# A gated DeltaNet encoder block: the triangular inverse with VectorE block turns and one 32x32 product for each join

## The chip, the cores and the metric

One Trainium2 chip, 8 cores (two dies of four). Each core computes 64 of the 512 tokens of the output, and all cores run one program. The metric is device time in microseconds of the slowest core, from launch to end. Times inside a profiled execution count from the first instruction of the core shown.

## The reference

One encoder block over 512 tokens of width 1024 in float32. Cut to what matters here:

```python
qkv = silu(dwconv_centred(n @ w_qkv, conv_qkv))          # q, k, v: 4 heads of 128
kb = k * beta[..., None]                                  # by chunk of 64 tokens, by head
a = where(strict, kb @ k.T * decay, 0.0)                  # 64 x 64, strictly lower triangular
t_inv = triangular_solve(eye + a, eye)                    # (I + A)^-1
u = t_inv @ (v * beta[..., None])
w = t_inv @ (kb * exp(g)[..., None])
# scan over chunks: state = decayed state + k^T (u - w @ state), both directions
```

Around it stand a gated convolution branch, output projections, a squared-ReLU feed-forward layer of width 4096, a per-layer embedding gate and a last RMSNorm. The inverse of `eye + a` is what the change touches.

## The kernel before, in words

Every core projects keys and values for all tokens (eight tiles `("kv", i, k)`, each of eight steps of six matmuls, L717 to L719) and computes the chunk maps and the scan for all chunks; queries, gates, output projections and the feed-forward layer are for its own 64 tokens only.

**The order is written out by hand.** `make_schedule` (from L184) builds one list, `SCHEDULE`. Every engine walks that list in order and runs its own part of a step if it has one, so each engine's queue has the same order of steps, and semaphores join the queues. The serial work (key products `kk`, `grow`, `join`, `cross`, `maps`, `links`, `base` and `step`) is put down one by one, and `fill(n)` puts n dense units behind each: first projection steps, then the jobs of `JOBS`, whose weights are streamed. Jobs in order: q with c, b with x, z, then wa, ga, gd, pp (gates), wd and wo (output projections), f1 and f2 (feed-forward), pg. A job's result is copied by ScalarE (`evac`), turned by TensorE (`turn`) and taken on by `finish`; GpSimd makes the gated convolution `ya` in the `finish` of the job with b and x (L1799 to L1808), and the first unit of wa needs it.

**The projection.** Each weight tile is split into a high and a low part (ScalarE L1116, VectorE L551, step `split`). PSUM holds two tiles; VectorE's normalisation (L1372) frees one. In `kv_conv` ScalarE makes the centre tap (L1122), VectorE the two others (L1375, L1376), ScalarE the SiLU (L1124); then TensorE turns the tile (`tokens`, L748).

**The inverse.** There are 20 sets of 64 x 64 (16 of the scan, 4 of the own chunk in the other direction) in two groups of ten, whose products go to one PSUM bank each. The inverse X is grown by doubling diagonal blocks. X is kept "compact": up to blocks of 32 it is nonzero only in its diagonal 32 x 32 quarters, so 32 columns hold it. Level l masks A (`level_masked`, L594, 128 x 1280) and makes `n_wide`. `grow(g, l)` multiplies it by X (`chunks`, L785, 64 x 64 tiles), and VectorE adds the identity: G (`g_c`, L1523). `join(g, l)` makes X G with a widened X^T (`tri_x`) as weights, and the new X^T = G^T X^T with a widened G (`g_wide`, two VectorE operations at L1528): two products. ScalarE copies X (L1164), X^T widened (L1167, twice) and X^T compact (L1168). Level 0 is a product of the mask with the identity; `first_inverse` (L1508, L1510) makes the first X^T. `cross` and `cross2` make the part from 32 to 64; `cross2` (L826) works in 32 x 32 tiles already, each of which writes its neighbour's quarter. ScalarE's `decayed_keys` (L1177, 16 copies) and VectorE's `scan_columns` stand in the same queues.

**The weight stream.** SyncE loads slabs of 1,024 KB in the order of `LOADS`, each into one of 14 slots, when the slot is free: five of `ring_a`, six of `ring_b` (after the last projection step), two of `ring_c` (after the third links step and the own queries, L639 on) and one of `a_wide` (after scan step 4). A slot given back by a job is free when its units have run. `FREE_FROM` (L297 to L308) assigns slots by the order in `SCHEDULE`, so that moving a step can move a slab to another slot.

The steps of one join, before:

```python
chunks(g, g, sets_of(tri_x, g), sets_of(g_c, g)).then_inc(join_s[g], 1)
pe.wait_ge(gwide_s[g], l)
chunks(g, 2, lambda rows, i: g_wide[g][rows, i, :], sets_of(xt_c, g)).then_inc(join_s[g], 1)
```

## Time and profile before

| | us |
|---|---|
| median of 3 runs (341.85 to 342.52) | 342.51 |
| the profiled execution | 340.41 |
| its span on the slowest core, core 1 | 338.6 |
| span of the fastest core, core 3 | 334.9 |
| TensorE busy (matmuls) | 299.6 |
| VectorE busy | 127.9 |
| ScalarE busy | 103.2 |
| GpSimd busy | 20.3 |
| moved from HBM | 73.77 MB |

TensorE is busy 88% of the span, but the share is a mean over stages with different limits, and the ends of matmuls are modelled. PE is TensorE, PEld its weight loads, DVE VectorE, ACT ScalarE, POOL GpSimd and SPq SyncE's queue, which issues the transfers. "PEclk" is the share of 2.4 GHz that TensorE was granted.

### The profile page before, as it was taken

The page shows a single profiled execution, that of the slowest core. Times are in us where ns is not written, and L with a number is a line of the kernel's source. Part 1 is how long each engine was busy: PE and PEld are TensorE (multiplying, and loading weights), DVE is VectorE, ACT ScalarE, POOL GpSimd, SP SyncE. Part 2 cuts the span into 40 slices and gives each one's busy share as a digit, 9 for nine tenths or more (in the row PEclk, how much of TensorE's full clock was granted, in tenths as well). Part 3 has the DMA queues.
Part 4 walks back from the last instruction along what each step waited for, and adds up shares of the span by engine and source line. Part 5 has one row for each costly group of instructions (what it writes and reads, how often), then busy time and mean ns, then how long its engine had stood idle before and what let it go on. Part 6 is the DMA issues. An engine that isn't in the chain of part 4 may idle for free.

```text
span 338.6 us, 6516 instructions; the slowest of 8 cores (334.9 to 338.6 us)
## 1 busy us (share of the span) xinstructions
PE 299.6 (88%) x2842; PEld 185.6 (55%) x2842; DVE 127.9 (38%) x272; ACT 103.2 (30%) x229; POOL 20.3 (6%) x26
## 2 busy tenths in 40 slices
PE   0479999959999899999889899969799999999773
PEld 0459998859999564744636455634333333333222
DVE  0894658687864524314322733132201000000222
ACT  2941479805624222461502122320011111000141
POOL 0670003000000100000310000000000000000000
PEclk9998999978999999999969999989888888888685
DMA  7999030030030399977930799999999999999900
GB/s 158 312 340 335 17 127 1 2 124 2 2 128 2 105 301 320 342 274 237 292 129 0 253 296 322 340 341 308 316 320 331 324 343 343 350 345 350 327 5 31
DMA packets 13195, 74.43 MB, mean 220 GB/s; under 512 B 1264, under 2 KB 3952, under 8 KB 4720
## 3 DMA queue, kind: packets, MB, share of 16 engines
q1 hardware_dynamic: 13168, 74.03, 65.7%
q8 instruction: 22, 0.36, 0.4%
q14 instruction: 5, 0.04, 0.0%
HBM read 73.77 MB, written 0.26 MB: 219 GB/s over the span
## 4 chain that ended last, share of the span: by engine, by line
PE 75%; DVE 12%; ACT 6%; issue 3%; DMA 2%; SPq 0%; DVEq 0%; ACTq 0%
PE dense L1003 38%; PE extra L785 10%; PE dense L717 4%; DVE n_lo L1344 3%; PE dense L718 3%; PE dense L719 3%; PE extra L858 3%; DMA xn<-x_in 2%; PE extra L902 2%; PE dense L1044 2%; PE dense L1019 2%; PE extra L832 1%; PE extra L730 1%; PE extra L892 1%; DVE a_wide L1571 1%
## 5 line engine op out<-in xcount | busy, mean ns | idle before, releaser
L717 PE MATMUL dense<-n_hi,kv_hi 128*128 128x264 f32 x128 | 42.5, 332 | 15.8 <-DVE kv_lo L551 13.2
L718 PE MATMUL dense<-n_lo,kv_hi 128*128 128x264 f32 x128 | 38.4, 300 | 0.0
L719 PE MATMUL dense<-n_hi,kv_lo 128*128 128x264 f32 x128 | 38.3, 299 | 0.0
L717 PEld LDWEIGHTS dense<-n_hi,kv_hi 128*128 128x128 f32 x128 | 26.0, 203 | 18.1 <-DVE kv_lo L551 13.8
L1003 PE MATMUL dense<-ring_b,k_t 128*64 128x512 f32 x80 | 27.6, 737 | 1.0 <-issue 1.0
L718 PEld LDWEIGHTS dense<-n_lo,kv_hi 128*128 128x128 f32 x128 | 26.3, 205 | 0.3 <-issue 0.2
L719 PEld LDWEIGHTS dense<-n_hi,kv_lo 128*128 128x128 f32 x128 | 26.1, 204 | 0.0
L1003 PE MATMUL dense<-ring_a,k_t 128*64 128x512 f32 x72 | 22.2, 699 | 1.0 <-issue 1.0
L1003 PE MATMUL dense<-ring_b,k_tok 128*64 128x512 f32 x56 | 21.6, 700 | 0.0
L1003 PE MATMUL dense<-ring_a,n_own 128*64 128x512 f32 x72 | 20.9, 613 | 0.0
L1003 PE MATMUL dense<-ring_b,n_own 128*64 128x512 f32 x72 | 20.6, 611 | 0.0
L1258 ACT ACTIVATE conv_t<-dense 128x512 f32<-128x512 f32 x7 | 4.2, 600 | 52.0 <-PE dense L1003 48.0
L1690 DVE TENSOR_TENSOR h_t<-h_t,dense 128x256 f32<-128x256 f32 x4 | 1.7, 418 | 41.2 <-PE dense L1044 41.2
L1344 DVE SCALAR_TENSOR_TENSOR n_lo<-xn,cols,n_hi 128x528 fp32r<-128x528 f32 x8 | 12.1, 1559 | 9.4 <-ACT n_hi L1097 9.4
L785 PEld LDWEIGHTS extra<-ring_c,a_wide 64*64 64x64 f32 x376 | 12.5, 135 | 2.9 <-issue 2.5
L1003 PEld LDWEIGHTS dense<-ring_a,k_t 128*64 128x64 f32 x72 | 6.6, 155 | 13.3 <-issue 13.3
L1003 PEld LDWEIGHTS dense<-ring_b,k_t 128*64 128x64 f32 x80 | 7.9, 164 | 10.8 <-issue 10.8
L785 PE MATMUL extra<-ring_c,a_wide 64*64 64x32 f32 x376 | 13.5, 220 | 0.0
L1122 ACT ACTIVATE conv_t<-sq_x,cols 128x512 f32<-128x512 f32 x8 | 5.8, 723 | 25.2 <-DVE sq_x L1372 25.2
L1003 PE MATMUL dense<-ring_a,k_tok 128*64 128x512 f32 x40 | 13.0, 699 | 0.0
L551 DVE TENSOR_TENSOR kv_lo<-ring_a,kv_hi 128x1024 fp32r<-128x1024 f32 x8 | 10.7, 1341 | 5.7 <-ACT kv_hi L1116 5.7
L1523 DVE TENSOR_TENSOR ring_c<-extra,ident 128x320 f32<-128x320 f32 x10 | 4.8, 487 | 20.5 <-PE extra L785 20.5
(307 smaller groups left out, 499.3 us busy)
## 6 DMA issues: line engine op xcount, KB each, us to landing
ring_b<-stream SPq DMA_DIRECT2D x29, 1024.0 KB, 13.4
ring_a<-stream SPq DMA_DIRECT2D x28, 1024.0 KB, 13.1
ring_c<-stream SPq DMA_DIRECT2D x6, 1024.0 KB, 10.2
a_wide<-stream SPq DMA_DIRECT2D x3, 1024.0 KB, 14.6
xn<-x_in SPq DMA_DIRECT2D x4, 528.0 KB, 9.7
ring_a<-stream SPq DMA_DIRECT2D x2, 512.0 KB, 9.5
masks<-masks_in SPq DMA_DIRECT2D x1, 800.0 KB, 12.0
h_t<-x_own SPq DMA_DIRECT2D x1, 256.0 KB, 12.7
```

The source lines that it names most:

```text
L551: return eng.tensor_tensor(lo, kv_weights(i), hi.bitcast(F32), ALU.subtract)
L717: mm(o, kv_hi[:, i % 2, w], n_hi[:, k, t], start=first_k, stop=False)
L718: mm(o, kv_hi[:, i % 2, w], n_lo[:, k, t], start=False, stop=False)
L719: last = mm(o, kv_lo[:, i % 2, w], n_hi[:, k, t], start=False, stop=last_k)
L785: last = mm(compact_bank(at)[half(e), i, :], lhs(half(e), i), rhs(half(e), i), start=True, stop=True)
L858: last = mm(at_head(at, half(e))(h), lhs[half(e), b * H + h, :], rhs[half(e), b, h, :], start=True, stop=True)
L902: last = mm(step_bank(n, h), step_map[n][:, h, :], states[(n - 1) % 2][:, h, :], start=False, stop=h % 2 == 1)
L1003: last = mm(dense[half(e), j % 2, :], x, weights(*at), start=k == 0, stop=last_unit)
L1019: last = mm(dense[n * HALO_M:(n + 1) * HALO_M, j % 2, :], halo_t[:, k, :], slab(s)[:, at * PW:(at + 1) * PW], start=r == 0, stop=last_r)
L1044: last = nc.tensor.transpose(turned(j)[:, i * P:(i + 1) * P], src, ident)
L1122: A(conv_chunks(i), kv_chunks(i, 1), ACT.Copy, scale=conv_tap(i, 1)).then_inc(tap_s, 1)
L1344: V.scalar_tensor_tensor(n_lo[:, k, :], xn[:, k, :], gain(k), n_hi[:, k, :].bitcast(F32), ALU.mult, ALU.subtract).then_inc(nlo_s, 1)
```

## The change

The first growth product is dropped: the first X^T is the level-0 mask folded to 32 columns plus the identity, made by VectorE, and VectorE turns its 32 x 32 blocks to get X. Each join keeps one product, X G, as 32 x 32 tiles with X^T as it is; X^T for the next level comes from VectorE turning X in 32 x 32 blocks. G is not widened any more, and the widened X^T is made once, by ScalarE, after the last join. `blocks` is the former loop of `cross2`. `kv_norm` becomes a step of its own, ahead of `kv_conv`. The split of tile 6, the seed and the first level mask, and the key lengths now stand ahead of tile 4's `kv_conv` in the list, twelve dense units follow instead of four, and the second group is followed by one unit instead of two.

```diff
@@ -168,15 +168,15 @@
     units = [("kv", i, k) for k in range(KD)]
-    ahead = [("split", i + 1)] if 0 < i < KV_TILES - 1 else []
+    ahead = [("split", i + 1)] if 0 < i < KV_TILES - 1 and i != H + 1 else []
     early = [("tokens", i - 2)] if i >= H + 2 else []
     late = [("tokens", i - 1)] if 2 < i <= H else []
-    return [*units[:2], *ahead, *early, *units[2:7], *late, *units[7:], ("kv_conv", i)]
-
-
-
-
-START_FILL, INVERSE_FILL, MAPS_FILL, SCAN_FILL = 4, 2, 1, 2
+    return [*units[:2], *ahead, *early, *units[2:7], *late, *units[7:], ("kv_norm", i), ("kv_conv", i)]
+
+
+
+
+START_FILL, INVERSE_FILL, MAPS_FILL, SCAN_FILL = 12, (2, 1), 1, 2
 OWN_MAPS = NB
@@ -185,16 +185,16 @@
     s = [("squares", 0), ("split", 0), ("squares", 1), ("squares", 2), ("squares", 3), ("split", 1)]
-    beside = {1: {1: [("sums",)], 5: [("norm",), ("kv_conv", 0), ("own_norm",)], 7: [("small", 0), ("small", 1)]},
+    beside = {1: {1: [("sums",)], 5: [("norm",), ("kv_norm", 0), ("kv_conv", 0), ("own_norm",)], 7: [("small", 0), ("small", 1)]},
               2: {k: [("small", k + 2)] for k in range(KD - 2)},
...
         if i == 0:
-            steps.pop()
+            del steps[-2:]
         if i == 2:
-            steps[-1:] = [("gates_in",), ("kv_conv", i), ("log_decays",)]
+            steps[-2:] = [("gates_in",), ("kv_norm", i), ("kv_conv", i), ("log_decays",)]
         for st in steps:
@@ -224,24 +224,27 @@
             s.append(dense.pop(0))
-    upto(("kv", H, KD - 2))
     upto(("tokens", H - 1))
-    s += [("kk", 0), ("kk", 1), ("key_factors",), ("make_k", 0), ("make_k", 1), ("seed",), ("level", 1)]
+    s += [("kk", 0), ("kk", 1)]
+    upto(("kv", H, KD - 1))
+    s += [("key_factors",), ("make_k", 0), ("make_k", 1)]
+    upto(("kv_norm", H))
+    s += [("split", H + 2), ("seed",), ("level", 1), ("key_lengths",)]
     fill(START_FILL)
-    for l in range(GROW):
-        for what in ("grow", "join") if l else ("grow",):
+    for l in range(1, GROW):
+        for what in ("grow", "join"):
             for g in range(GROUPS):
                 s.append((what, g, l))
-                fill(INVERSE_FILL)
-            if what == "grow" and l:
+                fill(INVERSE_FILL[g])
+            if what == "grow":
                 s.append(("level", l + 1))
-            if what == "grow" and l < 2:
-                s += [("scan_columns",)] if l else [("first_inverse",), ("key_lengths",)]
+                if l == 1:
+                    s.append(("scan_columns",))
     s.append(("decayed_keys",))
...
             s.append((what, g))
-            fill(INVERSE_FILL)
+            fill(INVERSE_FILL[g])
     upto(("tokens", KV_TILES - 1))
@@ -785,33 +787,27 @@
                 return last
+            def blocks(g, lhs, rhs, turn=0):
+
+                for i in range(g * GS, (g + 1) * GS):
+                    for t in range(4) if i < NB * H else (2, 3):
+                        last = mm(compact_bank(g)[quarter(t ^ turn), i - g * GS, :], lhs[quarter(t), i, :],
+                                  rhs[quarter(t), i, :], start=True, stop=True)
+                return last
+
             def sets_of(m, g):
...
             def grow(g, l):
-                if l == 0:
-                    pe.wait_ge(seed_s, 1)
-                    pe.wait_ge(ident32_s, 1)
-                    chunks(g, g, sets_of(n_wide[0], g), lambda rows, i: ident32[rows, :]).then_inc(gap_s[g], 1)
-                    return
                 pe.wait_ge(n_s, l)
...
                 pe.wait_ge(gev_s[g], l)
-                if l == 1:
-                    pe.wait_ge(seed_s, 3)
-                    pe.wait_ge(kcopy_s, H)
-                else:
+                if l > 1:
                     pe.wait_ge(xt_s[g], l - 1)
-                chunks(g, g, sets_of(tri_x, g), sets_of(g_c, g)).then_inc(join_s[g], 1)
-                pe.wait_ge(gwide_s[g], l)
-                if g == 1:
-                    pe.wait_ge(xt_s[0], l)
-                elif l > 1:
-                    pe.wait_ge(xt_s[1], l - 1)
-                chunks(g, 2, lambda rows, i: g_wide[g][rows, i, :], sets_of(xt_c, g)).then_inc(join_s[g], 1)
+                blocks(g, xt_c, g_c).then_inc(join_s[g], 1)
             def cross(g):
@@ -821,11 +817,7 @@
                 pe.wait_ge(xt_s[g], GROW - 1)
-                for i in range(g * GS, (g + 1) * GS):
-                    for t in range(4) if i < NB * H else (2, 3):
-                        last = mm(compact_bank(g)[quarter(t ^ 1), i - g * GS, :], g_c[quarter(t), i, :],
-                                  xt_c[quarter(t), i, :], start=True, stop=True)
-                last.then_inc(gap_s[g], 1)
+                blocks(g, g_c, xt_c, turn=1).then_inc(gap_s[g], 1)
             def four(o, lhs, rhs, start=True, stop=True):
@@ -1160,18 +1152,19 @@
             def join(g, l):
-                act.wait_ge(join_s[g], 2 * l - 1)
+                act.wait_ge(join_s[g], l)
                 A(of_group(x_c, g), compact_bank(g), ACT.Copy).then_inc(x_s[g], 1)
-                act.wait_ge(join_s[g], 2 * l)
-                for h in range(2):
-                    A(of_group(tri_x, g)[:, :, quarter(h)], compact_bank(2), ACT.Copy, scale=in_half[h])
-                A(of_group(xt_c, g), compact_bank(2), ACT.Copy).then_inc(xt_s[g], 1)
+                if l == GROW - 1:
+                    act.wait_ge(xt_s[g], l)
+                    for h in range(2):
+                        last = A(of_group(tri_x, g)[:, :, quarter(h)], of_group(xt_c, g), ACT.Copy, scale=in_half[h])
+                    last.then_inc(tri_s[g], 1)
             def decayed_keys():
...
                 act.wait_ge(kcopy_s, H)
-                act.wait_ge(join_s[1], 2 * (GROW - 1))
+                act.wait_ge(join_s[1], GROW - 1)
                 for b in range(NB):
@@ -1367,9 +1360,11 @@
                 last.then_inc(nown_s, 1)
-            def kv_conv(i):
+            def kv_norm(i):
                 dve.wait_ge(kv_s, i + 1)
                 V.tensor_tensor(in_banks(kv_normed(i)), kv_psum(i), in_banks(rs[:, 0, :]), ALU.mult).then_inc(kvn_s, 1)
+
+            def kv_conv(i):
                 dve.wait_ge(tap_s, i + 1)
@@ -1500,42 +1495,39 @@
                 dve.wait_ge(dsum_s, GROUPS)
-                level_masked(V, 0).then_inc(seed_s, 1)
-
-            def first_inverse():
-
+                link(level_masked(V, 0))
+                link(V.tensor_tensor(xt_c, n_wide[0][:, :, quarter(0)], n_wide[0][:, :, quarter(1)], ALU.add))
+                dve.wait_ge(ident32_s, 1)
+                V.tensor_tensor(xt_c, xt_c, ident32[:].unsqueeze(1).broadcast_to([P, SH, Q]), ALU.add).then_inc(seed_s, 1)
                 dve.wait_ge(seed_s, 1)
-                V.tensor_tensor(tri_x, n_wide[0], fold.unsqueeze(1).broadcast_to([P, SH, C]), ALU.add).then_inc(seed_s, 1)
-                dve.wait_ge(seed_s, 2)
-                V.tensor_tensor(xt_c, tri_x[:, :, quarter(0)], tri_x[:, :, quarter(1)], ALU.add).then_inc(seed_s, 1)
+                for g in range(GROUPS):
+                    turn_blocks(of_group(x_c, g), of_group(xt_c, g)).then_inc(x_s[g], 1)
+
+            def turn_blocks(to, src):
+                return V.transpose(to.rearrange("p i n -> p (i n)"), src.rearrange("p i n -> p (i n)"))
+
+            def join(g, l):
+
+                dve.wait_ge(x_s[g], l + 1)
+                turn_blocks(of_group(xt_c, g), of_group(x_c, g)).then_inc(xt_s[g], 1)
             def level(l):
-                if l == 2:
-                    dve.wait_ge(seed_s, 3)
                 level_masked(V, l).then_inc(n_s, 1)
             def grow(g, l):
-                dve.wait_ge(gap_s[g], l + 1)
-                if l == 0 and g == 0:
-                    dve.wait_ge(ident32_s, 1)
-                eye = ident32[:].unsqueeze(1).broadcast_to([P, GS, Q])
-                V.tensor_tensor(of_group(g_c if l else x_c, g), compact_bank(g), eye, ALU.add)\
-                    .then_inc(gev_s[g] if l else x_s[g], 1)
-                if l:
-                    dve.wait_ge(gev_s[g], l)
-                    for h in range(2):
-                        last = V.tensor_scalar(g_wide[g][:, :, quarter(h)], of_group(g_c, g), in_half[h], None, ALU.mult)
-                    last.then_inc(gwide_s[g], 1)
+                dve.wait_ge(gap_s[g], l)
+                V.tensor_tensor(of_group(g_c, g), compact_bank(g), ident32[:].unsqueeze(1).broadcast_to([P, GS, Q]), ALU.add)\
+                    .then_inc(gev_s[g], 1)
             def cross(g):
+                dve.wait_ge(gap_s[g], GROW)
+                V.tensor_copy(of_group(g_c, g), compact_bank(g)).then_inc(gev_s[g], 1)
+
+            def cross2(g):
+
                 dve.wait_ge(gap_s[g], GROW + 1)
-                V.tensor_copy(of_group(g_c, g), compact_bank(g)).then_inc(gev_s[g], 1)
-
-            def cross2(g):
-
-                dve.wait_ge(gap_s[g], GROW + 2)
-                dve.wait_ge(xt_s[g], GROW - 1)
+                dve.wait_ge(tri_s[g], 1)
                 tri = of_group(tri_x, g)
```

## Rows read from the trace of the kernel before

**Rows 1.** TensorE in order of time, core 1: start us, duration us, instructions merged.

```profile
66.65 0.39 PE L717 MATMUL dense<-n_hi,kv_hi 128*128 128x264 f32 x1
...
67.48 0.28 PE L717 MATMUL dense<-n_hi,kv_hi 128*128 128x264 f32 x1
...
73.36 2.35 PE L785 MATMUL extra<-ident,yx 64*64 64x32 f32 x40 [3.53 <-DVE yx L594]
...
151.77 0.89 PE L826 MATMUL extra<-ring_c 32*32 32x32 f32 x80
...
152.58 1.08 PE L1003 MATMUL dense<-ring_b,n_own 128*64 128x512 f32 x4
...
191.14 1.16 PE L874 MATMUL extra<-k_tok,ring_c 64*128 64x128 f32 x16
```

**Rows 2.** Waits of TensorE, core 1: total us, times, longest us.

```profile
PE extra L748 <- DVE v_tok L1384: 1.2, 1, 1.2
...
PE extra L832 <- DVE own_x L1638: 2.0, 1, 2.0
```

**Rows 3.** The chain of work that ended last: start us, duration us, what.

```profile
81.77 1.28 PE extra L785 x40
...
88.11 2.45 PE extra L785 x80
...
164.64 1.90 PE extra L858 x32
...
168.43 2.10 issue
```

**Rows 4.** Stretches: us, busy by engine (PE, PEld, DVE, ACT, POOL), PEclk, DMA share, GB/s.

```profile
72.00:79.00 7.00, 5.64 (x60) 5.34 (x62) 4.83 (x5) 3.31 (x4) 0.00 (x0) 0.51 0.01 2
...
171.00:178.00 7.00, 7.00 (x32) 3.07 (x30) 0.69 (x1) 0.00 (x0) 0.00 (x0) 0.51 0.30 122
...
229.00:238.00 9.00, 8.25 (x50) 3.99 (x48) 2.14 (x4) 0.60 (x1) 0.00 (x0) 0.99 0.91 295
...
238.00:311.00 73.00, 71.29 (x281) 23.68 (x278) 5.76 (x14) 6.66 (x12) 0.00 (x0) 0.81 0.99 336
...
323.00:328.00 5.00, 5.00 (x24) 1.57 (x20) 0.80 (x5) 1.69 (x3) 0.00 (x0) 0.81 0.00 0
```

**Rows 5.** SyncE's queue in order of time: the first issue into ring_c.

```profile
192.34 1.52 SPq L654 DMA_DIRECT2D ring_c<-stream  x2
```

**Rows 6.** Waits of TensorE on core 2, 280 to 325 us.

```profile
PE dense L1003 <- DMA ring_a<-stream: 3.4, 2, 1.8
```

**Rows 7.** VectorE's groups by shape, 60 to 150 us: busy us, mean ns.

```profile
L594 DVE TENSOR_TENSOR yx<-ring_c,masks 128x1280 f32<-128x1280 f32 x3 | 4.5, 1484 | 0.0
...
L1376 DVE SCALAR_TENSOR_TENSOR conv_t<-sq_x,cols,conv_t 128x512 f32<-128x512 f32 x5 | 3.8, 751 | 0.2
...
L551 DVE TENSOR_TENSOR kv_lo<-ring_a,kv_hi 128x1024 fp32r<-128x1024 f32 x3 | 3.7, 1224 | 2.2 <-ACT kv_hi L1116 2.2
...
L1372 DVE TENSOR_TENSOR sq_x<-dense,rs 128x528 f32<-128x528 f32 x4 | 2.8, 701 | 0.0
...
L1510 DVE TENSOR_TENSOR ring_c<-z_wide 128x640 f32<-128x640 f32 x1 | 0.8, 825 | 0.0
...
L1528 DVE TENSOR_SCALAR yx<-ring_c,masks 128x320 f32<-128x320 f32 x8 | 2.7, 383 | 0.1
...
L1449 DVE TENSOR_SCALAR k_cols<-k_cols 128x16 f32<-128x16 f32 x1 | 0.2, 175 | 0.0
```

**Rows 8.** GpSimd in order of time, 162 to 171 us.

```profile
165.96 1.30 POOL L1799 TENSOR_TENSOR ya<-bx,cols 128x256 f32<-128x256 f32 x2 [51.44 <-DVE bx L1678]
...
169.63 0.79 POOL L1808 TENSOR_TENSOR ya<-ya,ple 128x256 f32<-128x256 f32 x1
```

**Rows 9.** VectorE in order of time: the last masked keys.

```profile
70.37 1.42 DVE L1498 TENSOR_TENSOR ring_c<-ring_c,minus_c 128x512 f32<-128x512 f32 x2
```

**Rows 10.** ScalarE in order of time: one SiLU and the wait before it.

```profile
77.69 0.63 ACT L1124 ACTIVATE conv_t<-conv_t 128x512 f32<-128x512 f32 x1 [0.31 <-DVE conv_t L1376]
```

More of the change, by code:

```diff
@@ L414, in encoder_block @@
         n_wide = [by_set(lin[:, 0:A_N]) for lin in (yx_lin, a_lin)]
-        g_wide = [lin[:, A_N:A_N + GS * C].rearrange("p (i n) -> p i n", i=GS) for lin in (a_lin, yx_lin)]
         tri_x = by_set(z_lin[:, 0:A_N])
@@ L469, in encoder_block @@
         by_group = lambda name: [sem(f"{name}{g}") for g in range(GROUPS)]
-        kk_s, gap_s, gev_s, gwide_s, join_s, x_s, xt_s = (by_group(n) for n in (
-            "kk_done", "gap_done", "gap_copied", "gap_widened", "x_joined", "x_made", "xt_made"))
+        kk_s, gap_s, gev_s, join_s, x_s, xt_s, tri_s = (by_group(n) for n in (
+            "kk_done", "gap_done", "gap_copied", "x_joined", "x_made", "x_turned", "xt_widened"))
         ident32_s, seed_s, n_s, krun_s = (sem(n) for n in (
@@ L1531, in cross @@
+                V.tensor_tensor(of_group(g_c, g), compact_bank(g), ident32[:].unsqueeze(1).broadcast_to([P, GS, Q]), ALU.add)\
+                    .then_inc(gev_s[g], 1)
             def cross(g):
-                dve.wait_ge(gap_s[g], GROW + 1)
+                dve.wait_ge(gap_s[g], GROW)
                 V.tensor_copy(of_group(g_c, g), compact_bank(g)).then_inc(gev_s[g], 1)
             def cross2(g):
-                dve.wait_ge(gap_s[g], GROW + 2)
-                dve.wait_ge(xt_s[g], GROW - 1)
+                dve.wait_ge(gap_s[g], GROW + 1)
@@ L1741, in final @@
                         .then_inc(done_s, 1)
-            parts = {"squares": squares, "norm": norm, "own_norm": own_norm, "split": split, "kv_conv": kv_conv,
-                     "tokens": tokens, "gates_in": gates_in, "log_decays": log_decays,
+            parts = {"squares": squares, "norm": norm, "own_norm": own_norm, "split": split, "kv_norm": kv_norm,
+                     "kv_conv": kv_conv, "tokens": tokens, "gates_in": gates_in, "log_decays": log_decays,
                      "key_factors": key_factors, "key_lengths": key_lengths, "scan_columns": scan_columns, "spread": spread,
                      "decay": decay, "kk": kk, "make_k": make_k,
-                     "seed": seed, "first_inverse": first_inverse, "level": level, "grow": grow, "cross": cross, "cross2": cross2, "maps": maps,
+                     "seed": seed, "level": level, "grow": grow, "join": join, "cross": cross, "cross2": cross2, "maps": maps,
                      "links": links, "base": base, "step": state_made, "own_qk": own_qk_, "rows": rows, "own_q": own_q_,
```

## The prediction

> **What bounds the kernel now.** I read the stretches first, then the chain of waits, then TensorE in order of time, then the queues that start transfers. The run has two parts with different limits.
>
> From the last key product to the chunk maps (66 to 168 us) TensorE has work without a break, apart from one wait of 3.53 us for the first growth level's mask and one of 1.2 us for a token turn [rows 1, 2]. Read there that each join step lasts 2.45 us and each growth product 1.28 us, one after another between projection steps of 0.83 us (66.65 to 67.48) [rows 1, 3]. The first wait also costs clock: it was granted 0.51 (the 1.2 GHz level) from 72 to 79 us, and TensorE was busy 5.64 us of that, so about 5.64 x 0.49 = 2.8 us were lost on top [rows 4].
>
> The back part belongs to the weight stream. SyncE waits for the third links step before it loads the two slots of ring_c; that step starts at 191.14 and the issue is at 192.34 [rows 1, 5]. From there 40 slabs are left, and transfers run until about 323 us: 336 GB/s at a share of 0.99, nothing after 323 [rows 4]. A slab (1,024 KB) takes 1.049 MB / 336 GB/s = 3.12 us. Core 2, which does not run at the 0.81 of core 1's long stretch, waits for slabs in the second feed-forward job [rows 4, 6]. So work saved ahead of the third links step counts as far as it brings that step forward; work saved behind it mostly turns into waiting for slabs.
>
> **The change part by part.** First, what comes ahead of the third links step.
>
> (a) The first growth product goes for both groups: at full clock 2 x 1.28 = 2.6 us [rows 3]. (b) Each join keeps one product, in 32x32 tiles. The trace has that form already in the last step, 80 records from 151.77 to 152.58, so 0.81 us [rows 1]; eight joins save 8 x (2.45 - 0.81) = 13.1 us. The second group is taken alike. (c) The wait at 69.8 us goes with the product that waited: 3.5 + 2.8 = 6.3 us. (d) The 1.2 us wait for the token turn goes: the value tile before it is evacuated earlier against TensorE, because VectorE loses two widening operations of 0.38 us per join and no longer stands behind them [rows 2, 7].
>
> (e) Before the first gated job TensorE waits 2.10 us, and half clock follows from 171 to 178 us (7.00 x 0.49 = 3.4 us) [rows 3, 4]. It waits for GpSimd, which needs 165.96 to 170.42, 4.5 us, after the b and x turns [rows 8]. Then the order around it is unit, maps, unit, own scores; ScalarE copies the maps' results ahead of the b copy. After the change the turns stand behind the own-query step, where ScalarE is free, and ahead of a unit, a maps step, a unit and a links step: 1.0 + 1.9 + 1.0 + 1.2 = 5.1 us against 4.5 us plus about 0.7 us to start [rows 1, 3]. I take all 5.5 us as saved; if half a microsecond is missing it may all come back, a rival below.
>
> (f) Six dense steps of about 1.0 us (five units, one turn) that now stand ahead of the third links step move behind it: 6.1 us [rows 1].
>
> Sum: 2.6 + 13.1 + 6.3 + 1.2 + 5.5 + 6.1 = 34.8 us earlier.
>
> Now what is added. **The fourth tile's turn will wait.** After the key products TensorE has eleven projection steps to that turn and gets there at 66.65 + 11 x 0.83 = 75.8 us. The turn needs the tile's convolution, which VectorE now does last: after the masked keys (done 70.37 + 1.42 = 71.8 [rows 9]) come the norm 0.70, the weight split 1.22, the level-0 mask 1.48, two additions 2 x 0.82, two block turns, the level-1 mask 1.48, four small steps 0.7 and two taps 1.50 [rows 7]. A block turn (128x320) is not in this trace. Bounds: 0.38 us, the widening of the same shape, and 0.82 us, an addition twice as wide; I take 0.4, the row of its own size [rows 7]. The convolution ends at 71.8 + 8.7 + 0.8 = 81.3, the SiLU about 0.31 + 0.63 later [rows 10], so at 82.3: a wait of 6.5 us, in which VectorE is the cover that is gone. The clock will fall again; I take 2.8 us as for the old wait, between 0 and 3.4. The Trainium skill (VectorE: DVE Perf Modes, The three transpose paths) lists 311 ns for a 128x128 bf16 block turn; scaled by columns that is an estimate of 0.78 us here, and the sum would lose another 0.8 us; no row of this trace shows it.
>
> The split of tile 6 is ready at 71.8 + 0.70 + 1.22 = 73.7 for a step due at 74.1, so it hides. The eight later block turns stand on VectorE beside products and give back 8 x (2 x 0.38) us of widening; they cost nothing while a growth product, a join or dense steps of the other group run, and at most 8 x 0.8 us otherwise. ScalarE loses three copies in each of six joins. It now makes the 16 decayed keys ahead of the q copies, which holds VectorE's q taps and the second cross copy for some 5 us; TensorE has eight steps there, so nothing is lost by my count. Small waits for copies at the second growth, the second maps and the first links step: 0.8 us. Added: 6.5 + 2.8 + 0.8 = 10.1 us.
>
> The third links step comes 34.8 - 10.1 = 24.7 us earlier. **But two more slabs are left behind it**: fewer dense jobs are done by then, the wd slabs now take ring_c's slots, and 42 slabs follow instead of 40: 2 x 3.12 = 6.2 us. The stretch 229 to 238 moved 295 GB/s instead of 336 while SyncE waited for wd's slots [rows 4]; they come free earlier against the stream, 9 x (1 - 295/336) = 1.1 us back. The stream ends 24.7 - 6.2 + 1.1 = 19.6 us earlier. TensorE's lead at the end of wd is 24.7 - 6.1 + 2.0 (the wait for the o norm, now covered by six units [rows 2]) = 20.6 us, so it does not bind.
>
> The profiled execution took 340.41 us (span 338.6): 340.4 - 19.6 = 320.8. The median of the three runs shown is 2.1 us above it, so I forecast 342.5 - 19.6 = 322.9 us.
>
> **The rivals.** A: the wait for GpSimd stays, with its half clock. The margin in (e) is about zero, which speaks for it; the freed ScalarE queue speaks against. It stands ahead of the third links step: gain 19.6 - 5.5 = 14.1, so 328.4 us. Chance 0.20.
>
> B: VectorE becomes the bound between 82 and 105 us. For it: taps, split, token copy, masks and the scan columns all queue ahead of the growth additions that the joins wait for. Against: the widening pairs, 2 x 0.38 us a join, are gone from it. If each join waits 1 us, 8 us go: 330.9 us. Chance 0.13.
>
> C: the four row tiles of a 32x32 join write one bank and run one after another. Then 80 records cost 80 x 1.28 / 40 = 2.56 us, the joins lose 8 x 1.75 = 14.0 us of their saving, and 336.9 us result. The row at 151.77 (0.81 us for 80) speaks against it; there each tile writes its neighbour's quarter, now its own. Chance 0.03. The Trainium skill (TensorEngine Tiling (Array Packing), Gotcha 1: PSUM Pressure) says that row tiles cannot use one bank at once; that row disagrees already.
>
> D, slower: the block turn is slow in 4-byte data. Two stand on the path to the fourth turn and eight between a join and the next. At 0.4 + t each the cost is 10 x t; from t = 2.0 us it eats the whole gain. At 3 us each it would be 26 us: 349 us. No VectorE row of this width lasts over 0.5 us, so 0.04.
>
> E: the stream binds less than I say (half clock shorter, block turns hidden, slots free sooner) and the gain reaches 24 us: 318.5 us. Chance 0.07.
>
> **How the numbers follow.** My forecast has the remaining 0.53; its own range, with the clock loss and the block turn at their bounds, is 320 to 326 us. Differences under 0.2% (0.7 us) are about what a measurement of this kernel cannot tell from none. The range 317 to 332 takes in E, A and B and leaves out C and D and the tail of B. Faster holds the forecast, A, B, C and E: 0.95 after 0.01 for the case that A and C meet and use up the gain (19.6 - 5.5 - 14.0 = 0.1 us); slower is D, 0.04.
>
> **What would show it.** Right: no ident products; joins of about 0.8 us; a TensorE wait of 5 to 8 us near 76 us that VectorE's convolution and then ScalarE ends, with half clock after it; block turns near 0.4 us; no wait for GpSimd before the first gated job; the first ring_c issue near 167 to 168 us; transfers ending near 303 us; slab waits late on core 1. Wrong: joins still over 2 us (C), block turns over 2 us (D), or a ring_c issue after 175 us with waits between 85 and 165 us (A, B).

## The result and the profile after

The changed kernel takes 331.87 us (median of 4 runs, 330.05 to 334.20), the kernel before 342.51 us in the same session: a ratio of 0.968 (95% interval 0.960 to 0.976). The gain is 10.6 us; 19.6 were forecast. The profiled execution took 334.2 us (span 332.4 on its slowest core, against 338.6 before).

First the view of the cores (span, mean granted clock). They were 334.9 to 338.6 us before; now they differ by 9 us, so something acts on each core by itself.

```profile
core 1: 323.5 us, clock 0.953
core 5: 332.4 us, clock 0.934
```

TensorE in order of time, on core 1 (a quick one) and core 5 (the slowest); columns as in rows 1, in brackets the idle time ahead and what ended it:

```profile
core 1 of [0, 1, 2, 3, 4, 5, 6, 7], span 323.5 us
...
81.10 0.69 PE L750 MATMUL extra<-masks,conv_t 128*128 128x128 f32 x2 [6.74 <-ACT conv_t L1116]
...
115.77 0.42 PE L787 MATMUL extra<-ring_c,yx 64*64 64x32 f32 x8
118.48 0.75 PE L787 MATMUL extra<-ring_c,yx 64*64 64x32 f32 x19 [2.29 <-issue]
...
128.79 0.64 PE L995 MATMUL dense<-ring_a,n_own 128*64 128x512 f32 x1 [1.61 <-ACT conv_t L1251]
...
133.33 0.88 PE L787 MATMUL extra<-ring_c,a_wide 64*64 64x32 f32 x22 [0.95 <-issue]
...
core 5 of [0, 1, 2, 3, 4, 5, 6, 7], span 332.4 us
...
102.16 0.89 PE L794 MATMUL extra<-ring_c 32*32 32x32 f32 x80
102.98 0.39 PE L719 MATMUL dense<-n_hi,kv_hi 128*128 128x264 f32 x1
...
118.16 0.42 PE L787 MATMUL extra<-ring_c,yx 64*64 64x32 f32 x8
120.82 1.64 PE L787 MATMUL extra<-ring_c,yx 64*64 64x32 f32 x32 [2.24 <-issue]
...
135.78 0.77 PE L787 MATMUL extra<-ring_c,a_wide 64*64 64x32 f32 x18
139.51 1.49 PE L787 MATMUL extra<-ring_c,a_wide 64*64 64x32 f32 x22 [2.97 <-issue]
```

Read three things. A join (L794, answering to the joins of rows 3) takes 102.16 to 102.98, 0.82 us instead of 2.45 (core 5). The fourth turn (L750) waits 6.74 us, in place of the mask wait of rows 1. And inside the growth step of level 4 (L787, 115 to 123 us; called the fifth growth step below, since levels count from 0) TensorE stops in the first group, after 8 of its 40 matmul records, on all eight cores, for 1.84 to 3.38 us, released by "issue": nothing that the profile shows. The first cross step stops so too on some cores, 0 to 2.97 us, after 18 of 40. The remaining wait, 1.61 to 1.65 us on every core (L995), is for ScalarE.

The windows (columns as in rows 4; the first four are core 1's, the others core 5's) give the clock behind these waits:

```profile
core 1: us, PE busy (x) PEld busy (x) DVE busy (x) ACT busy (x) POOL busy (x), PEclk, DMA share, GB/s
78.00:85.00 7.00, 3.90 (x22) 3.67 (x24) 4.36 (x11) 2.92 (x4) 0.00 (x0) 0.51 0.01 2
119.00:122.40 3.40, 3.40 (x27) 1.60 (x25) 0.49 (x1) 0.00 (x0) 0.00 (x0) 0.50 0.97 320
136.10:139.50 3.40, 3.40 (x26) 1.18 (x22) 1.57 (x5) 1.85 (x7) 0.00 (x0) 0.50 0.28 108
309.20:320.00 10.80, 5.88 (x34) 3.31 (x34) 3.50 (x15) 5.01 (x12) 0.00 (x0) 0.86 0.00 0
...
121.20:124.60 3.40, 3.40 (x31) 1.89 (x29) 0.49 (x1) 0.00 (x0) 0.00 (x0) 0.50 0.99 325
131.40:134.90 3.50, 3.30 (x70) 1.63 (x72) 0.00 (x0) 0.69 (x3) 0.00 (x0) 0.51 0.99 330
138.30:148.50 10.20, 8.99 (x67) 6.07 (x68) 2.79 (x7) 4.74 (x16) 0.00 (x0) 0.50 0.25 103
240.00:310.00 70.00, 58.74 (x258) 19.12 (x254) 3.55 (x9) 5.34 (x9) 0.00 (x0) 0.98 0.99 339
318.20:323.00 4.80, 3.76 (x18) 1.27 (x18) 1.18 (x6) 2.67 (x6) 0.00 (x0) 1.00 0.00 0
```

SyncE's issues into ring_c on core 1, then on core 5 (answering to rows 5, 192.34 before):

```profile
175.02 0.80 SPq L656 DMA_DIRECT2D ring_c<-stream  x2
...
183.93 0.80 SPq L656 DMA_DIRECT2D ring_c<-stream  x2
```

On the eight cores they come at 174.8 to 183.9 us (190.8 to 192.3 before). From there 42 slabs take 134.2 us on both cores (the last lands at 309.2 and 318.2), and 14 us follow.

**The account.** On core 1 the waits that nobody forecast are 2.29 + 1.61 + 0.95 = 4.85 us, and the clock behind them 2 x 3.40 x 0.50 = 3.4: together 8.3 of the forecast lead of 24.7. 16.4 are left, and 17.3 with the 0.9 us that the half clock at the fourth turn cost less than forecast (1.9 for 2.8, see below); 192.34 - 175.02 is 17.3. On core 5 the waits are 2.24 + 0.27 (in a join) + 1.62 + 2.97 = 7.1, the clock 3.40 x 0.50 + 3.30 x 0.49 + 8.99 x 0.50 = 7.8, and it comes out of the fourth turn's wait 83.58 - 81.10 = 2.5 us behind core 1: 24.7 - 7.1 - 7.8 - 2.5 = 7.3; measured 8.4. The slowest of eight cores sets the time, so what counts is the core that lost most.

**A suspect.** The profile page's list of DMA queues has a queue "instruction": 22 packets of 16 KB. Where are they on core 5? Two windows of the DMA view (packets by queue):

```profile
DMA packets 351, 2.61 MB, mean 307 GB/s; under 512 B 32, under 2 KB 32, under 8 KB 32
## 3 DMA queue, kind: packets, MB, share of 16 engines
q1 hardware_dynamic: 351, 2.61, 98.9%
...
DMA packets 83, 0.58 MB, mean 291 GB/s; under 512 B 13, under 2 KB 13, under 8 KB 13
## 3 DMA queue, kind: packets, MB, share of 16 engines
q1 hardware_dynamic: 82, 0.57, 98.0%
q8 instruction: 1, 0.02, 2.8%
```

From 109.5 to 118 us, while four to seven slabs are under way, there is none; one comes between 118 and 120 (118.60 to 119.51 in the trace), when TensorE has just stopped (118.58), and it goes on 1.3 us after its end. On all eight cores TensorE goes on 1.0 to 1.5 us after the end of such a packet. And counting all of TensorE's records from the start (matmuls, weight loads, and the semaphore waits that the trace has), it stops at record 2,747 on every core, and elsewhere at 3,003, 3,260 and 3,516: 256 or 257 apart. Below, such a place is called a border. So the theory: TensorE's program comes in pieces of 256 instructions over the DMA engines that carry the slabs; while slabs queue a piece is late; the new join uses up pieces faster. The rival: the wait belongs to the step (a bank, a tile form, a hidden semaphore).

### The profile page after: what moved, and what is told of

Same layout as the page of the kernel before. It is cut to its first block, busy times and chain, and to the rows that moved or that the text cites. A ratio compares the mean times of both kernels' runs of the same rounds, so it can differ in the third digit from the quotient of the medians.

```text
span 332.4 us, 6334 instructions; the slowest of 8 cores (323.2 to 332.4 us)
## 1 busy us (share of the span) xinstructions
PE 277.4 (83%) x2770; PEld 171.0 (51%) x2770; DVE 124.6 (37%) x264; ACT 96.7 (29%) x210; POOL 20.4 (6%) x26
## 4 chain that ended last, share of the span: by engine, by line
PE 54%; DMA 20%; DVE 13%; ACT 7%; issue 4%; SPq 1%; DVEq 0%; ACTq 0%
PE dense L995 22%; DMA ring_b<-stream 10%; DMA ring_c<-stream 8%; PE extra L787 4%; PE dense L719 4%; DMA xn<-x_in 3%; PE extra L794 3%; PE dense L720 3%; PE dense L721 3%; DVE n_lo L1337 3%; PE extra L850 2%; PE extra L894 2%; PE dense L1011 1%; PE extra L824 1%; PE extra L732 1%
## 5 line engine op out<-in xcount | busy, mean ns | idle before, releaser
L719 PE MATMUL dense<-n_hi,kv_hi 128*128 128x264 f32 x128 | 42.8, 335 | 14.9 <-DVE kv_lo L553 12.5
L995 PE MATMUL dense<-ring_b,k_t 128*64 128x512 f32 x88 | 26.3, 597 | 2.0 <-issue 1.0
L995 PE MATMUL dense<-ring_a,n_own 128*64 128x512 f32 x72 | 24.0, 682 | 1.6 <-ACT conv_t L1251 1.6
L995 PE MATMUL dense<-ring_a,k_t 128*64 128x512 f32 x72 | 24.8, 595 | 0.6 <-issue 0.6
L995 PE MATMUL dense<-ring_b,n_own 128*64 128x512 f32 x72 | 23.3, 649 | 0.0
L995 PE MATMUL dense<-ring_b,k_tok 128*64 128x512 f32 x56 | 19.0, 597 | 4.6 <-DMA ring_b<-stream 4.6
L995 PE MATMUL dense<-ring_a,k_tok 128*64 128x512 f32 x48 | 19.6, 600 | 2.2 <-DMA ring_a<-stream 2.2
L995 PEld LDWEIGHTS dense<-ring_a,k_t 128*64 128x64 f32 x72 | 7.8, 137 | 12.9 <-issue 12.9
L1337 DVE SCALAR_TENSOR_TENSOR n_lo<-xn,cols,n_hi 128x528 fp32r<-128x528 f32 x8 | 10.6, 1368 | 8.5 <-ACT n_hi L1089 8.5
L995 PEld LDWEIGHTS dense<-ring_b,k_tok 128*64 128x64 f32 x56 | 5.5, 137 | 14.9 <-issue 7.7
L995 PEld LDWEIGHTS dense<-ring_b,k_t 128*64 128x64 f32 x88 | 8.1, 137 | 9.9 <-issue 8.0
L787 PEld LDWEIGHTS extra<-ring_c,a_wide 64*64 64x64 f32 x216 | 8.9, 153 | 6.8 <-issue 6.5
L1156 ACT ACTIVATE ring_c<-extra 128x320 f32<-128x320 f32 x8 | 3.5, 435 | 30.3 <-PE extra L794 30.3
L787 PE MATMUL extra<-ring_c,a_wide 64*64 64x32 f32 x216 | 9.7, 236 | 3.0 <-issue 3.0
```

Of the source, the lines that this page charges most:

```text
L719: mm(o, kv_hi[:, i % 2, w], n_hi[:, k, t], start=first_k, stop=False)
L787: last = mm(compact_bank(at)[half(e), i, :], lhs(half(e), i), rhs(half(e), i), start=True, stop=True)
L995: last = mm(dense[half(e), j % 2, :], x, weights(*at), start=k == 0, stop=last_unit)
L1156: A(of_group(x_c, g), compact_bank(g), ACT.Copy).then_inc(x_s[g], 1)
L1337: V.scalar_tensor_tensor(n_lo[:, k, :], xn[:, k, :], gain(k), n_hi[:, k, :].bitcast(F32), ALU.mult, ALU.subtract).then_inc(nlo_s, 1)
```

## The experiments

Ratios are to the kernel before, timed beside each run; the changed kernel's is 0.968. The kernel before took 342.5 to 346.2 us in these sessions, so compare ratios and not microseconds. Runs are numbered as they ran.

### Is it the supply of instructions?

**Run 1, two slabs under way** (SyncE paces the loads from ring_b to ring_c):

```diff
-            for s in LOADS[SLOTS_A:]:
-                load(s)
+            for n in range(SLOTS_A, len(LOADS)):
+                if first_b + 2 <= n < first_c:
+                    wait_slab(sp, LOADS[n - 2])
+                load(LOADS[n])
```

> One edit: from the third ring_b slab to the slab before ring_c, SyncE starts a slab only when the slab two before it has landed, so two slabs (2 MB) are under way instead of six to ten. The order of every engine is unchanged. Theory (TensorE runs out of instructions: its program comes in 16 KB pieces over the same DMA engines, and a piece stands behind the queued slabs): the waits with no releaser at the fifth growth step of group 0 (1.84 to 3.38 us on the eight cores) and in the first cross step (0 to 2.97 us) fall below 0.3 us, the instruction transfer that now starts at 116 to 120 us starts 3 us or more earlier relative to the growth step, the half clock behind these waits goes, the first ring_c issue comes at 168 to 173 us on every core instead of 175 to 184, and the time is 322 to 327 us. Rival (the wait is inside TensorE, a hidden semaphore, a tile or bank conflict): the waits stay at these steps at 2 to 3 us, and the time is 331 to 335 us, since slabs start later.

332.91 us, 0.963 (0.956 to 0.970). Core 0:

```profile
122.58 0.60 PE L791 MATMUL extra<-ring_c,yx 64*64 64x32 f32 x15 [2.00 <-issue]
```

The waits stayed, 2.0 to 2.7 us on five cores, 1.96, 1.09 and 0.31 on the others, and on six cores the instruction packets were as late as before. That is what the rival said; but two queued slabs may hold a packet up as long as six, so it decides little.

**Run 5, no slab under way** (ring_b held until the fifth growth step):

```diff
                 if by == "kv":
                     sp.wait_ge(kv_s, KV_TILES)
+                    sp.wait_ge(gap_s[0], GROW - 1)
```

> One edit: SyncE holds all six ring_b slabs back until the fifth growth step of group 0 is done, so that no slab is under way between the landing of the last key/value slab (91 to 97 us) and that step. If the instruction pieces are late because they stand behind slabs on the DMA engines, the piece that starts at 116 to 120 us now starts 4 us or more earlier against TensorE's progress and the wait with no releaser in that step, 1.84 to 3.38 us on the eight cores, falls below 0.3 us on all of them; the same wait may come back at a later step, where the slabs now run, and TensorE may wait for the first b and x slabs up to 8 us. If the piece is asked for late by TensorE's own sequencer whatever the DMA engines do, the wait stays at that step, at 2 to 3 us. Time is not the question here: 328 to 338 us.

332.31 us, 0.965 (0.961 to 0.970). Core 5, first the DMA view of 112 to 120 us, then TensorE:

```profile
DMA packets 2, 0.03 MB, mean 4 GB/s; under 512 B 0, under 2 KB 0, under 8 KB 0
## 3 DMA queue, kind: packets, MB, share of 16 engines
q8 instruction: 2, 0.03, 1.7%
```

```profile
116.56 1.35 PE L788 MATMUL extra<-ring_c,yx 64*64 64x32 f32 x40
...
128.32 0.77 PE L788 MATMUL extra<-ring_c,a_wide 64*64 64x32 f32 x18
132.06 0.88 PE L788 MATMUL extra<-ring_c,a_wide 64*64 64x32 f32 x22 [2.97 <-issue]
```

Alone on the engines, the packet starts 3.4 to 3.9 us ahead of record 2,747 (it was -1.0 to 0.3), and the step runs its 40 records without a stop on all eight cores. Once the slabs run, TensorE stops at the next borders, in the cross step (0.5 to 3.0 us on seven cores) and at record 3,772 in the first maps step (1.1 to 2.6 us on all). So the wait is the packet's, and slabs on the engines make it late; the time stays because the stop only moves.

**Run 6, one slab under way** (as run 1, with 1 in place of 2):

> As the paced run, but one slab under way instead of two, from the second ring_b slab up to ring_c. If the delay of an instruction piece grows with the bytes queued ahead of it, it falls from 4 to 5 us (six slabs, and two slabs alike) to under 3 us, the wait in the fifth growth step of group 0 falls below 1 us on most cores, and the time is 326 to 331 us unless TensorE then waits for slabs of the b and x job (then 330 to 336). If it does not depend on the queue, the wait stays at 2 to 3 us on most cores, as with two slabs under way.

342.21 us, 0.994 (0.990 to 0.997). In the growth step six cores wait under 0.6 us or not at all, two 0.8 and 0.9; in the first maps step six cores wait 0.6 to 1.1. Core 0, which stops at neither, windows and the third links step (L870):

```profile
110.00:150.00 40.00, 37.99 (x789) 21.11 (x786) 15.52 (x30) 14.69 (x43) 0.00 (x0) 1.00 0.58 205
150.00:182.00 32.00, 31.50 (x266) 19.42 (x268) 14.27 (x41) 6.36 (x18) 4.02 (x6) 1.00 0.60 205
```

```profile
166.59 1.16 PE L870 MATMUL extra<-k_tok,ring_c 64*128 64x128 f32 x16
```

With the packets nearly on time the clock stays full from 110 to 150 us on all eight cores, and on core 0 the third links step starts at 166.6 us; the forecast was 191.1 - 24.7 = 166.4 (173.7 on core 0 of the changed kernel). Core 0 is the best of them: on the eight cores it starts at 166.6 to 173.4, against 173.6 to 182.7 in the changed kernel. The time was outside what I expected: a slab at a time takes 5 us (3.2 in the stream), so SyncE's own queue reaches ring_c only at 181.6 us on core 0. What TensorE won, the stream lost.

**Runs 7 and 9, a whole piece, then half a piece, of throwaway instructions** ahead of the fourth turn (64 in run 7, 32 in run 9; the same edit otherwise):

```diff
+                if i == H:
+                    pe.wait_ge(kcopy_s, H)
+                    for _ in range(64):
+                        mm(extra[0:Q, 3, 0:Q], ident[0:Q, 0:Q], ident[0:Q, 0:Q], start=True, stop=True)
                 pe.wait_ge(silu_s, i + 1)
```

> 64 throwaway 32x32 products, 128 instructions, stand ahead of the fourth tile's turn, where TensorE waits 6.7 us anyway; the turn overwrites their bank. TensorE's program comes in pieces of 256 instructions, so every later border between pieces now falls 128 instructions earlier in the work. If the wait is one for a piece, it leaves the fifth growth step of group 0 and falls in the work up to 128 instructions earlier (in the unit or the second group's join just ahead), and the wait in the first cross step moves as well. If it belongs to the step (its bank, its tiles, a mask, a copy), it stays inside the growth step at 2 to 3 us.

The premise was wrong: each of these products makes four records, so 64 add 256, a whole piece (336.59 us, one execution). The stop came back at the same place of the work, record 3,003 = 2,747 + 256, on all eight cores. As a test it says nothing against the rival; hence the second.

> As the run with 64 throwaway products, with 32. Those 64 turned out as 256 instructions in the trace (two passes each), a whole piece, and the wait came back at the same product: the ninth of the fifth growth step of group 0. 32 make 128 instructions, half a piece. If TensorE waits at borders between pieces, the wait leaves that product on every core and falls half a piece away from it: at about the tenth product of the second group's fourth join (128 instructions earlier) or near the end of the fifth growth step of group 1 (128 later), and the wait in the first cross step leaves its 18th product likewise. If it belongs to the step, it stays at the ninth product. The time (one look) says nothing here.

One execution, 334.89 us. The fifth growth step of group 0 now runs through on all eight cores. Core 4, TensorE:

```profile
115.41 0.31 PE L798 MATMUL extra<-ring_c 32*32 32x32 f32 x13
116.87 0.75 PE L798 MATMUL extra<-ring_c 32*32 32x32 f32 x51 [1.14 <-issue]
117.55 1.08 PE L999 MATMUL dense<-ring_a,n_own 128*64 128x512 f32 x4
118.56 1.35 PE L791 MATMUL extra<-ring_c,yx 64*64 64x32 f32 x40
...
121.71 0.89 PE L791 MATMUL extra<-ring_c,yx 64*64 64x32 f32 x24
124.50 0.65 PE L791 MATMUL extra<-ring_c,yx 64*64 64x32 f32 x8 [1.90 <-issue]
```

It stops in the join before (record 2,748) and in group 1's growth step after (3,004), the borders themselves; on the other cores at 1,723, 3,004, 3,259, 3,515 and 3,771 (0.3 to 2.7 us), and on core 1 nowhere. These are the same borders, now at other places of the work. The rival is out.

### The waits with an owner

**Run 2, ScalarE's widening later** (at the second cross step, behind the q copies):

```diff
             def join(g, l):
...
-                if l == GROW - 1:
...
+            def cross(g):
+                for i in range(GROUPS if g == 1 else 0):
+                    act.wait_ge(xt_s[i], GROW - 1)
...
```

> One edit: ScalarE widens the two last X^T groups at the first step of the second cross product, behind the copies of the q job, instead of inside the last join step, where the copies of the q job's two results queued behind it. Theory: the wait of 1.61 to 1.65 us at the first b and x unit goes on every core, with the half clock that follows it on some; 1.6 to 3.3 us less in front of the third links step, so 328.5 to 330.5 us. Rival (the time is set by the instruction supply just there, so that TensorE only arrives earlier at the cross step and waits longer): the wait at the unit goes, that in the cross step grows by as much, and the time stays within 1 us of 331.9.

334.32 us, 0.970 (0.964 to 0.977), no better than the changed kernel. The rival: the 1.6 us are gone on every core, and the cross step, which stopped for 0 to 2.97 us, now stops on all eight for 1.76 to 3.75.

**Run 3, the fourth convolution first:**

```diff
-    s += [("split", H + 2), ("seed",), ("level", 1), ("key_lengths",)]
+    s += [("split", H + 2)]
+    upto(("kv_conv", H))
+    s += [("seed",), ("level", 1), ("key_lengths",)]
...
-START_FILL, INVERSE_FILL, MAPS_FILL, SCAN_FILL = 12, (2, 1), 1, 2
+START_FILL, INVERSE_FILL, MAPS_FILL, SCAN_FILL = 15, (2, 1), 1, 2
...
-                fill(INVERSE_FILL[g])
+                fill(0 if (what, l) == ("grow", 1) else INVERSE_FILL[g])
```

> VectorE convolves the fourth tile ahead of the seed instead of behind it, and TensorE does three more projection steps ahead of the first growth products (from the first join on the order is as before). Theory: the fourth turn's wait of 6.74 us falls below 1 us and the half clock after it goes (2 to 3.4 us); the first growth product may wait up to 2 us for the level-1 mask, which is 1.5 us later; the third links step comes 6 to 9 us earlier, and the time is 323 to 326 us. Rival 1 (VectorE is the bound there, so the wait only moves to the first growth product): wait there 4 us or more, 328 to 330 us. Rival 2 (instruction supply): TensorE reaches the dense instruction stretch earlier and waits there longer, 2.5 us or more on every core at the fifth growth step, 328 to 331 us.

333.51 us, 0.964 (0.956 to 0.973), over every range named: rival 1 in kind, though the wait went past the first growth product (0.5 us) to the join behind it. The turn waits 0.4 us, and the first join 5.20 us for a growth addition. VectorE on core 0 shows what that addition (L1522) stands behind:

```profile
81.86 0.75 DVE L1373 SCALAR_TENSOR_TENSOR conv_t<-sq_x,cols,conv_t 128x512 f32<-128x512 f32 x1
84.25 1.23 DVE L555 TENSOR_TENSOR kv_lo<-ring_a,kv_hi 128x1024 fp32r<-128x1024 f32 x1 [1.64 <-ACT kv_hi L1110]
85.39 0.68 DVE L1381 TENSOR_TENSOR v_tok<-extra,k_cols 128x512 f32<-128x512 f32 x1
85.99 0.88 DVE L1522 TENSOR_TENSOR ring_c<-extra,ident 128x320 f32<-128x320 f32 x2
```

The product ended at 80.0; the addition came at 86.0, behind the fifth tile's convolution and a weight split that waits for ScalarE.

**Run 4, the edits of runs 1 to 3 together:**

> The edits of the three runs before it together. If the three losses are independent and all stand ahead of the third links step: 331.9 - 7 (instruction supply, with its clock) - 2 (q copies) - 7 (fourth turn) = 316 us, between 312 and 321. If the stream of slabs takes over before that (pacing it or the slots of the last part): 321 to 326 us, with transfers that start no earlier than in the first of the four.

329.01 us, 0.953 (0.947 to 0.960): over both ranges and less than the sum, since the 5.2 us at the join stay and the borders still stop TensorE (0.9 to 3.5 us).

**Run 8, VectorE's order carried on:** on top of run 3,

```diff
+    for st in (("kv_norm", H + 1), ("kv_conv", H + 1), ("split", KV_TILES - 1)):
+        dense.remove(st)
-    s += [("seed",), ("level", 1), ("key_lengths",)]
+    s += [("seed",), ("kv_norm", H + 1), ("level", 1), ("key_lengths",)]
...
+                if (what, g, l) == ("join", 0, 1):
+                    s.append(("kv_conv", H + 1))
...
+                if l == 1:
+                    s.append(("split", KV_TILES - 1))
...
-                if l == 1:
+                if l == 2:
                     s.append(("scan_columns",))
```

> The order of the conv-first run carried on: VectorE also takes the fifth tile's norm ahead of the level-1 mask, and that tile's convolution behind the first join, and ScalarE and VectorE split the weights of tile 7 behind the first growth additions; the scan columns come one level later. The conv-first run showed the fourth turn's wait gone (0.4 us) and 5.2 us in its place at the first join, because the first growth addition stood behind the fifth tile's convolution and that split. Theory: that wait falls below 1.5 us, the first growth product waits about 1 us for its mask, and the half clock there goes for the most part; 5 us or more less ahead of the ring_b loads; the time is 325 to 329 us if the waits for instruction pieces stay as they are. Rival: VectorE has as much work as before in that stretch, so the 5 us come back at the next step that needs it (the second growth step, the fifth tile's turn or the split of tile 7), and the time stays at 331 to 334 us.

328.37 us, 0.951 (0.946 to 0.956), as the theory had it. Core 5:

```profile
79.92 2.52 PE L795 MATMUL extra<-ring_c,a_wide 64*64 64x32 f32 x72 [1.09 <-DVE a_wide L604]
82.37 0.89 PE L802 MATMUL extra<-ring_c 32*32 32x32 f32 x80
```

1.1 us for the mask, nothing at the join; on five cores 1.2 us come back at the growth step of level 2. The waits at record 2,747 are unchanged (1.55 to 3.53 us). Its interval lies below that of the changed kernel, so this version beats both.

**Run 10, run 8 with the late widening of run 2; run 11, that with one more dense step** behind each growth and join step of levels 3 and 4 (`INVERSE_FILL[g] + (l > 2)`). That is eight steps more; the cross steps, which have a line of their own, got none, though the expectation counts ten with them:

> The VectorE order of the eighth run together with the late widening of the second. The q copies' wait at the first b and x unit (1.6 us) goes. Supply theory: TensorE then runs dry longer at the piece borders behind it (first cross step, or the first maps step), so of the 1.6 us no more than half is kept: 326.5 to 328.5 us. If the supply were no limit there: 325 us or less.

> The run before it, with one more dense step behind each growth, join and cross step from the third level on, so that 256 instructions last longer there (the growth, join and cross steps issue 64 to 160 instructions in 0.8 to 1.3 us, a dense step four in 1.0 us). Supply theory: the waits with no releaser at piece borders fall from 2 to 4 us a core to under 1.5 us, and their half clock with them; ten more dense steps (about 10 us of work) stand ahead of the third links step, so that it comes 4 to 9 us later, but only 38 slabs are left behind it instead of 42 (12.5 us of stream); 319 to 326 us. Rival: the slabs for those steps are not there in time, TensorE waits for them ahead of the third links step, and what is won in the stream is lost there: 327 to 333 us.

330.30 us, 0.961 (0.954 to 0.969), and 329.90 us, 0.960 (0.954 to 0.967). Run 10 won nothing and missed its range: the cross step stops for 0.45 to 4.85 us. Run 11 missed the theory's range: TensorE still stops at record 2,748 for 1.8 to 3.0 us, and the added steps pushed ring_c to 176.1 to 183.0 us. Core 0:

```profile
118.41 1.12 PE L1003 MATMUL dense<-ring_a,n_own 128*64 128x512 f32 x2 [1.82 <-issue]
```

The 256 records ahead of that stop took 6.5 to 7.7 us (4.5 in the changed kernel), and the packet still started only when TensorE had nearly run out. It is not the rival either, since no slab is waited for there. So thinning out the instructions by this much is not shown to help; the cross steps were not tried.

**Run 12, run 8 with the two slabs of run 1:**

> The VectorE order of the eighth run with the pacing of the first (two slabs under way between the third ring_b slab and ring_c). If pacing alone is worth nothing, as the first run and the held run say within their intervals, the ratio to the kernel before is that of the eighth run, 0.951 (0.946 to 0.956), about 328 us. If two slabs under way shorten the delay of the instruction pieces a little, the waits at the piece borders fall from 1.6 to 3.5 us to 0.9 to 2.5 us and the ratio to 0.945 or less, 325 to 327 us. If the slabs that start later are missed ahead of the third links step, it is 0.96 or more.

326.44 us (323.58 to 328.50) against 342.52, a ratio of 0.953 for which there is no interval. The waits at record 2,747 fell to 1.5 to 2.1 us on seven cores; the last has 0.34 there and 3.48 us in the cross step. Whether pacing adds to run 8 stays open.

## Why the forecast was half right

**Right.** (a) and (b): no first products, joins of 0.80 to 0.82 us. (c) to (e): the mask wait, the 1.2 us at a token turn (0.34 now) and the wait for GpSimd are gone. From 66 to 115 us nothing waits over 0.4 us but the fourth turn, so B had no part in it either; A is out with the wait for GpSimd, C with the joins. The fourth turn waits 6.74 us (6.5 forecast). The two block turns on VectorE, core 1, take 0.90 us together (0.8 forecast, so D is out):

```profile
75.74 0.90 DVE L1507 STREAM_TRANSPOSE ring_c<-ring_c 128x320 f32<-128x320 f32 x2
```

The half clock there costs 3.90 x 0.49 = 1.9 us instead of 2.8. The 40 slabs of the kernel before took 130.4 us on core 1 (192.3 to 322.8), so 42 cost 134.2 - 130.4 = 3.8 us more (5.1 forecast), and about 1.5 us less follow the last one than before.

**Wrong: the term "small waits 0.8 us", and with it "24.7 us earlier".** I looked for waits for copies only. In its place stand 1.6 us behind ScalarE's widening and the stops at piece borders, with their clock: 8.3 us on core 1, 14.9 on core 5. My sign for it came (ring_c after 175 us, waits between 85 and 165), but neither A nor B is its cause. That 331.87 us lies inside 317 to 332 is luck: the upper part of that range was there for A and B, which did not happen, and the forecast's own range, 320 to 326, was missed by 5.9 us. What I costed at nothing is the supply of instructions. A join issues the same 160 records as before, in 0.8 us instead of 2.45. On core 1 TensorE now goes from record 2,491 to 2,747 in 4.5 us (111.5 to 116.0), while slabs run; the kernel before took 5.9 to 9.8 us for each 256 there (records 2,491 to 3,771). If its borders have the same numbers, its packets started at least 3 us ahead of them; between 100 and 165 us it has no stop released by "issue" on any core. Density alone is not enough, though: up to record 2,235 (104.2 us on core 1) the changed kernel runs 256 records in 4.07 us on every core, and passes that border without a stop, its packet 3.1 us or more ahead. There the DMA engines are all but idle (core 1, a share of 0.02):

```profile
100.00:104.50 4.50, 4.50 (x178) 4.13 (x164) 1.87 (x3) 0.88 (x2) 0.32 (x2) 1.00 0.02 4
```

Shown by the runs: the borders (shifted), the slabs as what makes the packet late (held), and that with little lateness the third links step comes near its forecast place (one slab). Only argued: when TensorE asks for a piece, which the trace does not show, and so why the packets of the kernel before were in time.

The Trainium skill (Runtime: NRT & Kernel Launch, Instruction fetch mechanics) says that an engine's program is refilled in blocks of 16 KiB, 256 instructions, and that crossing a border is mostly hidden. The trace agrees with the size; hidden it was in the kernel before, and not here, where borders cost 1.8 to 3.4 us.

## What to carry to other kernels

Shorter products are also denser instructions. Where they run while the DMA queues are full, look for stops with no releaser and count records between them; here 256 in 4.5 us stopped, and so did 256 in 6.5 to 7.7 us (run 11). A wait removed shortly ahead of such a border, with slabs under way, was paid again at it (run 2); one removed before the slabs start was a gain (run 8). And on one engine's queue a step taken earlier moves its wait to whatever now stands behind it.

## What the hardware showed that I had not expected

An instruction packet of 16 KB, 0.9 to 1.5 us long, started 3.2 to 4.5 us after the record (2,575) at which it starts with the DMA engines free (run 5), and on six cores no less with two slabs under way (run 1). TensorE goes on 1.0 to 1.6 us after its end. A 32-bit product of 32x32 makes four records (two weight loads, two passes). And the granted clock of the back part rose on core 1 from 0.81 [rows 4] to 0.95 (core 5 has 0.98, shown above), while a slab took 3.3 us before (130.4 / 40) and 3.2 after (134.2 / 42): the slabs set the pace there.
